# First gate and up products without the shift, its part added as a bias

### What is the reference?

```python
def modulated_norm(x, g, shift, scale):
    return rmsnorm(x, g) * (1 + scale) + shift

def swiglu(h, wg, wu, wd):
    return (jax.nn.silu(h @ wg) * (h @ wu)) @ wd

# first_block, first lines of layer 0
c_act = jax.nn.silu(c)
mod = (c_act @ w_ada[l] + b_ada[l]).reshape(b, N_MOD, 1, D_MODEL)
sh1, sc1, g1, sh2, sc2, g2, sh3, sc3, g3 = [mod[:, i] for i in range(N_MOD)]
h = modulated_norm(x, norm_g[l, 0], sh1, sc1)
x = x + 0.5 * g1 * swiglu(h, ffn_wg[l, 0], ffn_wu[l, 0], ffn_wd[l, 0])
```

### What was edited?

The rows are scaled first without the shift: `hf = x * rstd`, and `hf * gmod` (gmod is the gain by 1 + scale) is split. The first chunk's gate and up products run on these. The shift's part of them, `sh1 @ W` for the chunk's 256 columns of each weight, is computed by column products from an unsplit copy of the weights (`opening_w`), turned into columns, and added as `opening_bias`: in ScalarE's silu for the gate, in VectorE's product for the up. The quarters of the shift's product stand between the first chunk's products. The loads' order becomes: scale, gate, a quarter of the shift, up, two quarters, the second gate, the last quarter, the second up, down. After the first chunk the rows are rebuilt with the shift, tile by tile, and the second chunk's gate product, peeled from its loop, takes them as they come. The zero products between the shift's quarters go. Renamed semaphores, the declaration of `opening_bias` and other small edits are left out below.

```diff
...
@@ -405,6 +406,7 @@
         def first_place(n, r):
 
             return first_places[4 * n + r]
+        opening_w = plain_over("exps"), spare[0][:, :]
         n_loads = [len(w) for w in widths]
         by_head = {(u % 3, first["blk2"][u % 3] + u // 3): u for u in (11, *UQ_UNITS)}
 
...
@@ -563,12 +565,21 @@
                 sp.dma_start(first_place(n, r).rearrange("p (k n) -> p k n", k=2),
                              rows_.rearrange("(k p) n -> p k n", p=P)).then_inc(piece_landed[4 * n + r], 16)
 
-            for n in range(2):
-                for r in range(4):
-                    first_load(n, r)
-                if n == 0:
-                    load(0, 0, kxn(a["ffn_wg"][0, 0], 0, CH))
-            load(1, 0, kxn(a["ffn_wu"][0, 0], 0, CH))
+            def opening_load(s, w):
+
+                sp.dma_start(opening_w[s].rearrange("p (k n) -> p k n", k=KT), kxn(w, 0, CH)).then_inc(landed[s], 16)
+
+            for r in range(4):
+                first_load(0, r)
+            opening_load(0, a["ffn_wg"][0, 0])
+            first_load(1, 0)
+            sp.wait_ge(ada_used[0], 2)
+            opening_load(1, a["ffn_wu"][0, 0])
+            first_load(1, 1)
+            first_load(1, 2)
+            load(0, 1, kxn(a["ffn_wg"][0, 0], CH, CH))
+            first_load(1, 3)
+            load(1, 1, kxn(a["ffn_wu"][0, 0], CH, CH))
             load(2, 0, a["ffn_wd"][0, 0][0:CH, :].rearrange("(k p) n -> p k n", p=P))
             def dense(stage, layer, j, ada):
                 wg, wu, wd = a["ffn_wg"][layer, j], a["ffn_wu"][layer, j], a["ffn_wd"][layer, j]
...
@@ -1014,25 +1025,76 @@
             first_quarter(0, 3)
             warm(4)
             ada_turn(0)
-            wait("lam_prod")
+            wait("first_taken")
             pe.matmul(ps[:, 0, 400:402], ones, lam[:, 0:2], start=True, stop=True).then_inc(sem("lam_sum"), 1)
-            for r in range(4):
-                warm(6)
-                first_quarter(1, r)
-            warm(6)
-            ada_turn(1)
             pe.wait_ge(sem("lam_exp"), 1)
+
+            def opening_products():
+
+                def part(w, s, k, m, rows, o, start, stop):
+
+                    c = slice(k * 2 * P + m * P, k * 2 * P + (m + 1) * P)
+                    return pe.matmul(o, w[s][:, c], rows, start=start, stop=stop, skip_group_check=True)
+
+                pe.wait_ge(high[0], 1)
+                for k in range(KT):
+                    wait("h_ready")
+                    for m in range(2):
+                        part(whi, 0, k, m, h_both[:, k, :, :], ps[:, m, :], k == 0, False)
+                first_quarter(1, 0)
+                pe.wait_ge(split[0], 1)
+                for k in range(KT):
+                    for m in range(2):
+                        mm = part(wlo, 0, k, m, hhi[:, k, :], ps[:, m, 0:T], False, k == KT - 1)
+                mm.then_inc(used[0], 1)
+                own(7)
+                wait("first_up_split")
+                for m in range(2):
+                    if m:
+                        first_quarter(1, 1)
+                        pe.wait_ge(split[1], 1)
+                    for k in range(KT):
+                        c = slice(k * 2 * P + m * P, k * 2 * P + (m + 1) * P)
+                        mm = three(ps[:, 7, m * T:(m + 1) * T], whi[1][:, c], wlo[1][:, c], hhi[:, k, :], hlo[:, k, :],
+                                   k == 0, k == KT - 1, shared=True)
+                mm.then_inc(used[1], 1)
+                first_quarter(1, 2)
+                first_quarter(1, 3)
+                ada_turn(1)
+                own(6)
+                for g in range(2):
+                    for k in range(KT):
+                        j = k % 4
+                        mm = pe.matmul(ps[32 * j:32 * j + 32, 6, g * T:(g + 1) * T], mod(0, 0, k).to_broadcast([P, 32]),
+                                       opening_w[g][:, k * CH:(k + 1) * CH], start=(k < 4), stop=(k >= 4), skip_group_check=True)
+                mm.then_inc(sem("first_turned"), 1)
+
+            def opening_columns():
+
+                wait("first_taken")
+                for i in range(4):
+                    mm = pe.matmul(ps[:, 6, i:i + 1], root[:, i * P:(i + 1) * P], ones[:, 0:1], start=True, stop=True)
+                mm.then_inc(sem("first_turned"), 1)
+                freed[6] = (sem("columns_out"), 2)
 
 
             def chunked(stage, layer_v=None, nv=5):
                 b0, ch, count = first[stage], chunk0[stage], NCH
 
-                def gate(c):
+                def gate(c, rebuilt=False):
                     pe.wait_ge(split[0], c + b0[0] + 1)
                     pe.wait_ge(sem("gate_summed"), c + ch)
-                    for m in range(2):
+                    if rebuilt:
                         for k in range(KT):
-                            mm = both_parts(0, k, m)
+                            wait("h_ready")
+                            if k == 4:
+                                opening_columns()
+                            for m in range(2):
+                                mm = both_parts(0, k, m)
+                    else:
+                        for m in range(2):
+                            for k in range(KT):
+                                mm = both_parts(0, k, m)
                     mm.then_inc(used[0], 1)
 
                 def up(c):
@@ -1067,25 +1129,25 @@
 
                 for o in range(16):
                     pe.matmul(ps[:, 2 + o // 4, (o % 4) * P:(o % 4 + 1) * P], zeros[:, :], zeros[:, :], start=True, stop=True)
-                pe.wait_ge(split[0], b0[0] + 1)
                 if ch:
+                    pe.wait_ge(split[0], b0[0] + 1)
                     pe.wait_ge(sem("gate_summed"), ch)
 
                 def second():
                     own(7)
-                    if ch:
-                        pe.wait_ge(split[1], b0[1] + 1)
-                        pe.wait_ge(sem("hid_done"), ch)
-                    else:
-                        wait("first_up_split")
-
-                first_two(second, summed=True, second_half=None if ch else lambda: pe.wait_ge(split[1], 1))
+                    pe.wait_ge(split[1], b0[1] + 1)
+                    pe.wait_ge(sem("hid_done"), ch)
+
+                if ch:
+                    first_two(second, summed=True)
+                else:
+                    opening_products()
 
                 def pair(i, v=None):
 
                     for half in range(2):
                         c = i * 2 + half
-                        gate(c + 1)
+                        gate(c + 1, rebuilt=stage == "ffn0" and isinstance(c, int) and c == 0)
                         up(c + 1)
                         if v is not None and half:
                             ada_reduce(v, i, i + weighed[stage])
...
@@ -1778,14 +1843,15 @@
             norm(width=T)
             wait("lam_sum")
             act.activation(lam[:, 2:4], ps[:, 0, 400:402], ACT.Exp).then_inc(sem("lam_exp"), 1)
-            refill(0)
-            act.wait_ge(sem("mod_ready"), 2)
-            norm_high(mod(0, 0))
+            act.wait_ge(landed[0], 16)
+            act.activation(whi[0][:, :], opening_w[0], ACT.Copy).then_inc(high[0], 1)
+            for k in range(3, KT):
+                if k in (3, 4, 6):
+                    wait("first_rows")
+                copy(hhi[:, k, :], hf[:, k, :], gmod[:, k:k + 1]).then_inc(sem("h_high"), 1)
             act.wait_ge(landed[1], 16)
-            act.activation(columns(whi[1], 0, KT), columns(raw[1], 0, KT), ACT.Copy).then_inc(sem("first_up_high"), 1)
-            act.activation(columns(whi[1], 1, KT), columns(raw[1], 1, KT), ACT.Copy).then_inc(high[1], 1)
-            turn[1] += 1
-            refill(2)
+            act.activation(columns(whi[1], 0, KT), columns(opening_w[1], 0, KT), ACT.Copy).then_inc(sem("first_up_high"), 1)
+            act.activation(columns(whi[1], 1, KT), columns(opening_w[1], 1, KT), ACT.Copy).then_inc(high[1], 1)
 
             def chunked(stage):
                 b0, ch, count = first[stage], chunk0[stage], NCH
@@ -1824,7 +1890,23 @@
                     if down and not last:
                         split_high(2, c + b0[2])
 
-                chunk(0, 0, down=False)
+                if stage == "ffn0":
+                    gate_low_part(0)
+                    split_high(0, 1)
+                    act.wait_ge(used[1], 1)
+                    act.wait_ge(sem("mod_ready"), 2)
+                    norm_high(mod(0, 0))
+                    split_high(1, 1)
+                    act.wait_ge(sem("gate_summed"), 1)
+                    wait("columns_out")
+                    for m in range(2):
+                        half = silu[:, m * T:(m + 1) * T]
+                        ins = act.activation(half, half, ACT.Silu, bias=opening_bias[:, m:m + 1])
+                    ins.then_inc(sem("silu_done"), 1)
+                    high_hidden(0, 0)
+                    split_high(2, 0)
+                else:
+                    chunk(0, 0, down=False)
```

(108 more changed lines are left out.)

### What does the profiler show before the change?

The page is one execution under the profiler, slowest core; times in us unless marked ns, Lnnn a source line. Parts: engine busy times, 40 slices in busy tenths (PEclk is TensorE's granted clock), DMA queues, the critical chain, the costliest instruction groups (busy, mean ns, idle before and its releaser), DMA issues.

```text
span 1470.3 us, 26643 instructions
## 1 busy us (share of the span) xinstructions
PE 1384.7 (94%) x11434; PEld 1246.2 (85%) x11434; DVE 891.0 (61%) x1033; ACT 621.7 (42%) x739; POOL 21.1 (1%) x28
## 2 busy tenths in 40 slices
PE   7999999999999999999999999999999999996576
PEld 5999998988999989999999999999999999763223
DVE  3887776647877778777776665555486654420002
ACT  3543445545434455444443353444446652420002
POOL 0000000400000000000000000000000000000000
PEclk9999999999999999999999999999999999998879
DMA  9988876615988867888565555554556749799996
GB/s 364 323 324 300 300 283 200 178 58 196 321 300 300 314 227 274 317 293 287 204 197 172 173 172 171 185 186 152 158 174 187 250 162 391 298 421 421 420 420 275
DMA packets 202753, 380.43 MB, mean 259 GB/s; under 512 B 12966, under 2 KB 155563, under 8 KB 190892
## 3 DMA queue, kind: packets, MB, share of 16 engines
q1 hardware_dynamic: 202306, 379.07, 71.9%
q10 hardware_dynamic: 362, 0.14, 0.0%
HBM read 377.61 MB, written 1.05 MB: 258 GB/s over the span
## 4 chain that ended last, share of the span: by engine, by line
PE 75%; DMA 10%; DVE 7%; ACT 4%; SPq 2%; issue 2%; DVEq 0%; ACTq 0%
PE ps L765 17%; PE ps L767 16%; PE ps L766 16%; PE ps L793 9%; PE ps L794 5%; DMA plain_whi<-in_w_exp_down_dram 4%; DMA ada_raw<-in_w_exp_down_dram 2%; DVE wlo L2167 2%; DMA arena<-in_w_exp_down_dram 2%; DVE arena L2223 2%; ACT whi L1711 2%; PE ps L1562 1%; DMA plain_whi<-in_w_ada_dram 1%; DMA raw<-in_ffn_wd_dram 1%; PE ps L1546 1%
## 5 line engine op out<-in xcount | busy, mean ns | idle before, releaser
L2167 DVE TENSOR_TENSOR wlo<-raw,whi 128x2048 fp32r<-128x2048 f32 (+3 forms) x189 | 423.3, 2241 | 192.2 <-ACT whi L1711 191.8
L1711 ACT ACTIVATE whi<-raw 128x2048 fp32r<-128x2048 f32 (+3 forms) x189 | 353.0, 1870 | 147.9 <-PE ps L767 134.6
L765 PE MATMUL ps<-h_both,whi 128*128 128x256 f32 x1320 | 379.7, 288 | 4.5 <-DVE h_both L2691 3.2
L767 PE MATMUL ps<-h_both,wlo 128*128 128x256 f32 x1320 | 374.6, 284 | 0.0
L766 PE MATMUL ps<-h_both,whi 128*128 128x256 f32 x1320 | 374.6, 284 | 0.0
L765 PEld LDWEIGHTS ps<-h_both,whi 128*128 128x128 f32 x1320 | 252.1, 191 | 11.5 <-issue 4.3
L766 PEld LDWEIGHTS ps<-h_both,whi 128*128 128x128 f32 x1320 | 252.3, 191 | 0.2
L793 PE MATMUL ps<-h_both,whi 128*128 128x512 f32 x704 | 252.2, 401 | 0.0
L767 PEld LDWEIGHTS ps<-h_both,wlo 128*128 128x128 f32 x1320 | 252.2, 191 | 0.0
L794 PE MATMUL ps<-h_both,wlo 128*128 128x256 f32 x704 | 197.4, 280 | 0.0
L765 PE MATMUL ps<-hidhi,whi 128*128 128x256 f32 x640 | 182.1, 284 | 0.0
(11 more groups left out here) (382 smaller groups left out, 1909.7 us busy)
## 6 DMA issues: line engine op xcount, KB each, us to landing
ada_raw<-in_w_ada_dram SPq DMA_DIRECT2D x66, 1024.0 KB, 5.3
raw<-in_ffn_wg_dram SPq DMA_DIRECT2D x44, 1024.0 KB, 7.0
raw<-in_ffn_wu_dram SPq DMA_DIRECT2D x44, 1024.0 KB, 5.4
raw<-in_ffn_wd_dram SPq DMA_DIRECT2D x44, 1024.0 KB, 6.8
raw<-in_w_in_dram SPq DMA_DIRECT2D x18, 1024.0 KB, 5.4
raw<-in_w_in_c_dram SPq DMA_DIRECT2D x12, 1024.0 KB, 5.5
raw<-in_w_in_ab_dram SPq DMA_DIRECT2D x8, 1024.0 KB, 8.6
raw<-in_w_exp_gate_dram SPq DMA_DIRECT2D x7, 1024.0 KB, 12.2
```

The costliest lines, as they stand in the source:

```text
L765: pe.matmul(o, wh, xh, start=start, stop=False, skip_group_check=shared)
L767: return pe.matmul(o, wl, xh, start=False, stop=stop, skip_group_check=shared)
L1711: ins = act.activation(view(whi[s], True), view(raw[s], False), ACT.Copy)
L2167: ins = dve.tensor_tensor(view(wlo[s], True), view(raw[s], False), view(whi[s], True).bitcast(F32), ALU.subtract)
```

### What were the times without the change?

| | us |
|---|---|
| median of 3 runs | 1472.74 (1470.31 to 1473.08) |
| profiled execution | 1472.12 |
| its span | 1470.3 |
| TensorE matmul busy | 1384.7 (94%) |
| VectorE busy | 891.0 (61%) |
| ScalarE busy | 621.7 (42%) |

### Did it help?

About level: a run takes 0.17% more time than it did.

| | us |
|---|---|
| before, median of 19 runs | 1472.84 |
| changed, median of 19 runs | 1474.2 |
| ratio, 95% interval | 1.0017 (1.0009 to 1.0024) |
| profiled execution, its span | 1471.91, 1470.0 |

The change makes the kernel slower by about 0.17%: the ratio stands for 2.5 us, the means of the runs differ by 2.4 us and the medians by 1.4. The profiled executions can't show that at their ends. That of the changed kernel was the fastest of its 19 runs, and later stages differ by a microsecond or two from run to run: by ScalarE's table loads it is 1.5 us behind at one place (1201.8 for 1200.3 us) and 0.2 us at a later one (1232.4 for 1232.2), and at the end it is 0.3 us ahead. The opening and the first layer can be compared row by row.

The account below looks back on a forecast made before the run. The opening was taken to wait for data, with TensorE then keeping its gains unless another engine holds it back; a kept lead of about 3.5 us gave 1472.7 - 3.5 = 1469.2 us, range 1466.0 to 1472.8.

Parts of the forecast that it names:

- Later chunks, where VectorE has slack, keep the lead: After the second down product: TensorE's remaining lead of 3.3 to 3.6 us lasts through the later chunks, giving 1469.2 us.
- TensorE leads by 4.5 us at the third gate product and by 3.3 to 3.6 at the second down product: First layer: third gate product begins at 60.4 us, before 65.0; second down product waits for a split ending about 73.1.
- VectorE ends the third gate split at 60.4 us, 60.7 before: After the opening: despite eight added scalings and two column copies, VectorE ends the third gate weight's split at about 60.4 us.
- TensorE leads by 6 to 7 us at the second gate product: End of the opening: rebuilt rows and second gate product come at about 41 us, against a start at 47.6 before.
- The order of events in the opening: Opening: gate products start at about 22.4 us, TensorE is filled to about 38, the shift is ready at 39.5.
- the stated way to slower: Opening: TensorE's clock halves and VectorE's added work delays the third gate split 5 us or more; about 1474 us, slower 0.09.

### Why was the prediction wrong?

The prediction said 1469.2 us; the change measured 1474.2 us against 1472.84, ratio 1.0017 (1.0009 to 1.0024), slower where faster was forecast.

The main cause: **between the opening and the third chunk's end the change makes VectorE 2.7 us later, and VectorE had less than 1 us to spare there, so TensorE ends up waiting for it.** VectorE begins the modulation sums at 55.80 us for 53.11 before, and copies the summed vector, without which TensorE can't turn it and go on, at 84.25 for 81.94. TensorE waits 2.5 us for it and is 2.0 us behind at ScalarE's read of the fourth gate product (91.05 for 89.04). One VectorE operation of 2.28 us added to the kernel before, with nothing else changed, made it slower by a ratio of 1.0028 (1.0016 to 1.0039); one operation of 2.29 us cut to 0.29 in the changed kernel brought it to 1.0002 (0.9991 to 1.0012). That interval and the change's own overlap between 1.0009 and 1.0012, but both trials point the same way. In the trace of the second TensorE still waited 1.8 us for the copy, which came 1.8 us earlier, since it came to the turn 1.1 us earlier itself. Leaving out the column products alone gave 1.0013 (1.0003 to 1.0022), which settles nothing. With VectorE relieved in both kernels, its splits of the gate and up weights cut to 128 of 2048 columns, the change comes out faster (0.9978 against 0.9994, intervals that just overlap).

The size is explained in part. Of the 2.0 us, 1.1 us are left when the layer has ended (229.04 for 227.97 us), and the ratio stands for 2.5. Where the rest is lost no trace shows; the profiled execution of the changed kernel was the fastest of its 19 runs.

**"Later chunks, where VectorE has slack, keep the lead": this step failed.** The prediction looked at the splits that TensorE takes and not at the copy of the summed vector, which had almost none: before, the copy ended at 81.94 + 0.42 = 82.36 us, and TensorE turned the vector at 82.80, straight after its down product. VectorE itself had waited 0.29 us for TensorE at 76.54. So with a VectorE no later than before, TensorE could have gained some 0.7 us here, an estimate from these two numbers, and not 3.5; a VectorE that is later than that costs nearly its whole delay. With VectorE relieved in both kernels the lead was 0.8 us. What makes the copy late is its place, not its data: the sum that it copies was done at 77.0 us before and at 75.7 in the changed kernel, but the copy stands behind VectorE's splits and the hidden tile. No run moved it forward.

**"TensorE leads by 4.5 us at the third gate product and by 3.3 to 3.6 at the second down product": it led by 1.4 and 0.7.** So most of the forecast lead was gone before it came to the copy. The steps that follow show where.

**"VectorE ends the third gate split at 60.4 us, 60.7 before": it ended at 63.4.** The list of work was right, the times were not, and all of the error stands ahead of the end of the second up weight's split: from the end of that one (50.3 us, forecast 47.1) the forecast allowed 13.3 us and it took 13.1. The shift was ready at 41.3 us and not 39.5. Its last piece landed at 37.1 us, as forecast (37), but its last two quarters stand behind the up product on TensorE and ended at 40.07. This trace's first quarter for the scale also took 1.75 us for 1.07 before, and moved what follows by 0.95 us. Then VectorE waited 1.90 us for the columns to be turned, which was not in the sum. Against the kernel before, VectorE is later because the down weight's first split, begun at 41.69 before, while TensorE was in the first chunk, now stands behind the rebuilt rows, with 2.2 us of its own, which the forecast had, and a wait of 1.11 us.

Before, the loads hid a slow first quarter; now TensorE is the limit of the opening. Two more traces of the kernel before show it, the one with the operation added to VectorE and the one with its splits cut, both unchanged in the first chunk: their first quarters took 1.42 and 1.57 us, and still their first gate products began at 35.25 and 35.08 us, ahead of the 35.97 before. In the first of them VectorE was free for the modulation sums at 52.39, so the 2.7 us are the low end: by this trace it is 3.4.

**"TensorE leads by 6 to 7 us at the second gate product": it led by 4.2.** It began at 43.24 against 47.43. The 13 us of earlier start mostly went into what had been hidden in waiting for loads: quarters (4.3 us), and 3.2 us from their end to the second gate product, of which the column products take 1.9. That gate product itself took 6.8 us instead of 5.8, since four more products turn the columns inside it, and 1.24 us of waiting for the hidden tile followed: the second up product began at 51.24, 2.0 us ahead of the 53.24 before. Against the two other traces, where it began at 52.52 and 52.10, the lead is 0.9 to 1.3 us. That was all there was left to keep.

**The order of events in the opening was right**: the products started at 22.86 (22.4 forecast), at a granted clock of 1.00, and one half of the stated way to slower, VectorE's added work, is the one that came about. But it was priced as needing 5 us or more of delay and a low clock. The third gate split was 2.7 us late, and the clock stayed at 1.00 from 15 to 50 us; that was enough. That this way was to end at about 1474 us, where the median came out, is luck.

The Trainium skill, "Perfetto Trace Analysis", section Optimization Strategies, says to speed up the engines that block the critical path when the matmul engine stands idle. The trace agrees: TensorE's 2.52 us of idle time ended with VectorE's copy, and with one operation ahead of the copy shortened the ratio fell to 1.0002. In the kernel before nobody waited for this copy; there the sign was the 0.4 us between its end and TensorE's turn, not a wait.

### What carries over to other kernels?

Before a stage is started earlier, look up every point where the limiting engine takes something from another one, and measure how long before its use each was ready; the smallest of these distances, and what the other engine itself waits for the limiting one, is about all that can be gained (here 0.4 and 0.3 us). An opening that waits for loads hides helper work on all engines; filling the wait with real products uncovers it, and the splits that were done in the gap have to go somewhere.

### What did the runs show of the hardware?

TensorE's clock fell after one short wait and stayed full after three others. In the trace of the changed kernel with one split shortened, a wait of 1.80 us for the copy was followed by a granted clock of 0.62 from 84 to 88 us:

```profile
83.70 0.63 PE L806 MATMUL ps<-h_both,whi 128*128 128x512 f32 x1
...
84.34 0.63 PE L806 MATMUL ps<-h_both,whi 128*128 128x512 f32 x1
...
88.01 0.40 PE L806 MATMUL ps<-h_both,whi 128*128 128x512 f32 x1
...
88.36 0.39 PE L806 MATMUL ps<-h_both,whi 128*128 128x512 f32 x1
```

A pair of products took 0.64 us instead of 0.35, which cost 1.5 us up to the next read. In the same place a wait of 2.52 us in the changed kernel, one of 2.52 us without its column products and one of 1.40 us in the kernel before with VectorE delayed left the clock at 1.00. So it is not shown that the wait brought the fall. The Trainium skill, "TensorE: Matmul & The Clock Gate", Part 1, says that the clock is at half rate unless activity releases it; the pace of 0.63 for 0.40 us here agrees with a fall to the low level for part of the stretch.

A lower clock may be why the kernel with VectorE delayed lost more (ratio 1.0028, 4 us) than the 1.8 us seen in its stage. Its two fastest executions, of 1471.7 and 1471.75 us, had a mean granted clock of 0.981 and 0.980 over the span, the other ten, of 1474.9 to 1478.4 us, one of 0.974 to 0.978. Where in these the clock was lower no trace shows.
